# State-space layer on eight cores: norm, picking of a core's own columns and scan in one program stage, with PE picking and outputs of two passes together

## The diff under test

What it does, part by part:

- **No blocks of their own.** `norms`, `scan` and `ScanTables` go; `state_space` is one more set of engine programs in the first block, whose barrier now lies behind the GELU. Tiles are placed by hand, with one set for each of the four passes.
- **PE picks.** ACT makes eight matrices `pick_apart` (identity times one entry of `pick`) in `project_out`. PE multiplies them with the eight cores' columns and adds up in PSUM: `select_x` (64 matmuls of 130 columns, of which 24 lie ahead of the last square sum), `select_u` and `select_states` (8 matmuls of up to 272 columns each, per pass). ACT copies `x` and `u` out of PSUM, DVE reads the states there.
- **Loads begin per pass.** SP stores the two tiles of `h` that a pass needs, waits for these two and loads the pass's `U`. `G` of passes 0 and 1 and the tables of pass 0 are loaded in `project_out`.
- **Fewer short runs.** Tables lie in DRAM as one run for each partition; the decay row is no longer stored but filled in by ACT. The Toeplitz kernels are unfolded in DRAM during `diff_mixer`: 64 DRAM to DRAM transfers on GpSimd's queue (8 for each of the 8 parts, after a wait for the part's kernel stores); the scan then loads one run for each partition.
- **d in the kernel.** d * h is put into the Toeplitz kernel by one more small matmul for each pair in `ScanPrep` (identity, 32 columns, times `d_apart`, 16 columns); the own columns of h, and DVE's adding at the end, go.
- **Outputs of two passes together.** PE writes the 17 rows of four tiles (two of each of two passes) at partitions 0, 32, 64, 96 of the two banks `half`. ACT copies all four at once (2 copies), PE turns them with 8 transposes, ACT takes the GELU from PSUM (2 instructions and one for the two columns before).
- ACT loads the tables for Ln and Gelu ahead, by activations of one element (`out_idle`).

The core of the diff (waits on semaphores partly left out):

```diff
+def select_x(pe, p, env, n):
+    banks = (env["halves"][0][:, :], env["halves"][1][:, :], env["four"][:, 0:BANK])
+    ...
+    for k in range(k0, k1):
+        for c in (*range(1, CORES), 0):
+            ...
+            last = pe.matmul(banks[n][:, o + h0:o + W], p.apart[:, c, :], p.x1[:, k, c * OWN + h0 - HALO:(c + 1) * OWN],
+                             start=(c == 1), stop=(c == 0))
+    @block.sync
+        def inputs(r):
+            ...
+            for k in range(r * KT, (r + 1) * KT):
+                sp.wait_ge(*NA.after(f"shift{k}"))
+                sp.dma_start(env["h_d"][k * P:(k + 1) * P].rearrange("p n c -> p (n c)"), shifted[k // 4][:, k % 4, :]).then_inc(h_stored[r], 16)
+            sp.wait_ge(h_stored[r], 16 * KT)
+            for n in range(STEP):
+                sp.dma_start(U[r][n * GROUP_W:(n + 1) * GROUP_W, :, :], h[STEP - 1 - n]).then_inc(in_landed[r], 16)
+    @block.tensor
+        def select_states(r):
+            ...
+            for c in (*range(1, CORES), 0):
+                ...
+                last = pe.matmul(o[:, :, :, i0:WC], apart[:, c, :], st[:, :, :, c0:c0 + WC - i0], start=(c == 1), stop=(c == 0))
+        def place(half, s, i):
+            r, g = 2 * half + s // KT, s % KT * KD + i
+            return r, g, accY[i // 4][s * SLOT:s * SLOT + WC, i % 4 * P:(i % 4 + 1) * P]
+        ...
+        inputs(0)
+        select_u(0)
+        ...
+        inputs(1)
+        select_u(1)
+        pe.wait_ge(*NA.after("ln_w"))
+        select_states(0)
+        inputs(2)
+        select_u(2)
+        select_states(1)
+        inputs(3)
+        select_u(3)
+        select_states(2)
+        for half in range(2):
+            pe.wait_ge(out_landed[half], 16 * 4)
+            ...
+            for i in range(KD):
+                for s in range(SLOTS):
+                    from_u(half, s, i)
+                for part in range(2):
+                    for s in range(SLOTS):
+                        last = from_states(half, s, i, part)
+            last.then_inc(TY, 1)
+            turn_y(half)
+    @block.vector
+        for r in range(1, PASSES):
+            products(r)
+            back(r - 1)
+            scans(r)
+        back(PASSES - 1)
```

More of the change, by code:

```diff
@@ L54 @@
 TURNS = NSTEP + WC
+TAB_ALL, TAB_OWN = QPART * NSTEP, QPART * WC
+TAB = TAB_ALL + TAB_OWN
+PASS_TILES = 2 * QPAIRS * GROUP_W // P
 RING = 8
@@ L313, in build @@
                 project_out(nc, a, env, block)
[L315 to L330, removed]
+                state_space(nc, a, env, block)
+        sums.close()
+        second_tail(nc, a, {**env, "halo": pick[:, CORES:CORES + 1]}, xw, yw, out)
 class Modulation:
@@ L831, in __init__ @@
         self.bz = at("bbar_apart", 183, [P, 2, QPART, 2, GROUP_W])
+        self.same, self.d_apart = at("same_feature", 204.75, [P, GROUP_W]), at("d_apart", 204.8125, [P, 2, GROUP_W])
         self.pg = env["halves"][1][:, 2 * P:4 * P]
@@ L902, in pe_steps @@
                                 last = pe.matmul(o[0:2 * GROUP_W, :], self.bz[:, part, q, :, :].rearrange("p e h -> p (e h)"),
-                                                 self.ca[:, part, q * NQ:q * NQ + P], start=(part == 0), stop=(part == 1))
+                                                 self.ca[:, part, q * NQ:q * NQ + P], start=(part == 0), stop=False)
+                            last = pe.matmul(o[0:2 * GROUP_W, 0:GROUP_W], self.env["ident"][:, q * 2 * GROUP_W:(q + 1) * 2 * GROUP_W],
+                                             self.d_apart[:, r % 2, :], start=False, stop=True)
                         else:
@@ L916, in dve_steps @@
         dve.wait_ge(self.in_p, 32)
+        c.link(dve, dve.tensor_reduce(out=self.same[:, :], in_=self.env["ident"][:, :].rearrange("p (b h) -> p h b", h=GROUP_W),
+                                      op=ALU.add, axis=AX.X))
         c.ts(dve, bc[:, 3, :], bc[:, 3, :], -1.0, ALU.mult)
@@ L1019, in pool_program @@
                 pool.dma_start(k_d[:, q0:q0 + QPART, i, KPAD - P:], kp[i * GROUP_W:(i + 1) * GROUP_W, :, :]).then_inc(self.k_out, 16)
+            if not r:
+                pool.wait_ge(self.k_zeros, 32 * PREP_PARTS)
+            pool.wait_ge(self.k_out, 32 * (r + 1))
+            tz_d = part(env["tz_d"], r)[0].rearrange("p (g c) -> p g c", c=P)[:, 2 * q0:2 * (q0 + QPART), :]
+            kernel = k_d.rearrange("h q e c -> h (q e) c")[:, 2 * q0:2 * (q0 + QPART), :]
+            for n in range(STEP):
+                pool.dma_start(tz_d[n * GROUP_W:(n + 1) * GROUP_W], kernel[:, :, n * GROUP_W:n * GROUP_W + P]).then_inc(self.tz_out, 16)
         pool.wait_ge(self.ca_out, 16 * PREP_PARTS)
@@ L1022, in pool_program @@
             pool.wait_ge(out, 16 * PREP_PARTS)
-        pool.wait_ge(self.k_out, 32 * PREP_PARTS)
+        pool.wait_ge(self.tz_out, 16 * STEP * PREP_PARTS)
 class TurnTables:
@@ L1079, in pool_program @@
         for r in range(PREP_PARTS):
-            pool.wait_ge(*self.R.after("table", r))
             pool.wait_ge(*self.A.after("cos", r))
-            tab_d, q0 = self.env["tab_d"][r * QPART // QPAIRS], r * QPART % QPAIRS
-            pool.dma_start(tab_d[:, :, q0 * TURNS:(q0 + QPART) * TURNS], self.tab[:, :, :]).then_inc(self.out, 16)
+            parts = QPAIRS // QPART
+            pool.dma_start(self.env["tab_d"][r // parts][:, r % parts, :], self.tab[:, :, :].rearrange("p i c -> p (i c)")).then_inc(self.out, 16)
         pool.wait_ge(self.out, 16 * PREP_PARTS)
@@ L1101, in __init__ @@
         self.a, self.env = a, env
+        self.apart, self.idle = at("pick_apart", 184, [P, CORES, P]), at("out_idle", 151.96875, [P, 1])
+        self.picked, self.selected = sem("out_pick_apart"), sem("out_x_selected")
         self.x1 = env["x1"] = at("x1", X1_KIB, [P, KD, S])
@@ L1202, in _ @@
         next(loads)
-        sp.wait_ge(env["diff_gate"].mul, 2 * HEADS)
+        sp.wait_ge(stream.done, last_half)
         sp.dma_start(turns.step_no[:, :], a["step_no"]).then_inc(turns.landed, 16)
@@ L1240, in _ @@
         act.wait_ge(p.weighed, 2)
+        for c in range(CORES):
+            act.activation(p.apart[:, c, :], env["ident"][:, :], ACT.Copy, scale=env["pick"][:, c:c + 1]).then_inc(p.picked, 1)
         for t in range(KD):
@@ L1246, in _ @@
             next(side, None)
-        square(KD - 1)
         for _ in side:
             pass
+        act.activation(p.idle[:, :], eps[:, 0:1], ACT.Ln)
+        square(KD - 1)
     @block.vector
```

650 lines of the change are left out of this document (300 added, 350 removed).

## The program it belongs to

```python
def rms_norm(x, g):
    return x * lax.rsqrt(jnp.mean(x * x, axis=-1, keepdims=True) + RMS_EPS) * g

# first_block ends with rmsnorm(x, final_g); then, in the second block:
h = rms_norm(x, norm1_g) * (1.0 + sc1) + sh1          # 1024 positions x 1024 features
# s5_mixer: 64 groups of 16 features, 64 complex states each
u = h.reshape(bsz, seqlen, 64, 16)
bu = einsum(u, bbar)                                  # complex
state_t = abar * state_{t-1} + bu_t                   # scan over the 1024 positions
y = real(einsum(c, state)) + d * h
y = gelu(y)                                           # then y @ ssm_w_out, gated, and the rest
```

## Where the time went without the edit

| | |
|---|---|
| median of 3 runs | 1489.71 us |
| the profiled execution | 1495.54 us |
| its span (first to last instruction, slowest core, core 6) | 1493.7 us |
| spans of the eight cores | 1470.8 to 1493.7 us |
| PE busy / DVE busy / ACT busy / POOL busy, share of the span | 85% / 55% / 34% / 8% |
| DMA, mean over the span | 166 GB/s |

### One profiled run, no edit

One profiled execution on the slowest core, in us unless ns is written; L12 is line 12 of the kernel. 1 busy time (PEld: TensorE's weight loads), 2 busy tenths in 40 slices (PEclk: granted clock), 3 DMA queues, 4 the chain that ended last, 5 costly groups with the idle time before them and its releaser, 6 DMA issues. The chain is left out here.

```text
span 1493.7 us, 20042 instructions; the slowest of 8 cores (1470.8 to 1493.7 us)
## 1 busy us (share of the span) xinstructions
PE 1274.0 (85%) x7822; PEld 1070.8 (72%) x7822; DVE 826.2 (55%) x1634; ACT 512.4 (34%) x1008; POOL 124.2 (8%) x162
## 2 busy tenths in 40 slices
PE   5799998999877899999977999702567999999998
PEld 4677765777765667777655877502556999999997
DVE  3667854345774788787855656483974222053220
ACT  5622334455442245454655322142011211112111
POOL 0000000000002000100000000062650000000000
PEclk8999989899998999999998999955777999999999
DMA  7465740314655012121034755329995888888884
GB/s 228 135 191 170 217 139 17 109 60 141 208 178 177 31 60 61 64 73 61 33 109 140 242 188 188 108 105 189 228 204 148 255 297 285 290 291 284 294 286 161
DMA packets 105659, 248.03 MB, mean 166 GB/s; under 512 B 17878, under 2 KB 50518, under 8 KB 104408
## 3 DMA queue, kind: packets, MB, share of 16 engines
q1 hardware_dynamic: 98108, 221.29, 49.5%
q0 software_dynamic: 7456, 25.45, 4.8%
HBM read 220.73 MB, written 25.97 MB: 165 GB/s over the span
## 5 line engine op out<-in xcount | busy, mean ns | idle before, releaser
L230 PE MATMUL half<-hH,wH 128*128 128x512 f32 x576 | 241.6, 419 | 17.5 <-ACTq L590 5.2
L230 PE MATMUL half<-hH,wL 128*128 128x512 f32 x576 | 230.2, 400 | 0.0
L230 PE MATMUL half<-hL,wH 128*128 128x512 f32 x576 | 230.1, 399 | 0.0
L2566 PE MATMUL tail_acc<-tail_h,tail_ring 128*128 128x131 f32 (+1 forms) x1792 | 202.0, 274 | 0.0
L2566 PEld LDWEIGHTS tail_acc<-tail_h,tail_ring 128*128 128x128 f32 x1792 | 201.5, 190 | 0.0
L230 PEld LDWEIGHTS half<-hH,wH 128*128 128x128 f32 x576 | 111.9, 194 | 47.0 <-issue 21.8
L230 PEld LDWEIGHTS half<-hH,wL 128*128 128x128 f32 x576 | 111.3, 193 | 25.1
L230 PEld LDWEIGHTS half<-hL,wH 128*128 128x128 f32 x576 | 112.0, 194 | 22.3 <-issue 1.2
L2528 DVE TENSOR_TENSOR tail_scaled<-tail_acc,tail_rstd 128x131 f32<-128x131 f32 (+3 forms) x112 | 32.9, 294 | 126.0 <-PE tail_acc L2566 125.3
L2566 PE MATMUL tail_acc<-tail_g,tail_ring 128*128 128x128 f32 (+1 forms) x832 | 96.4, 275 | 0.0
L2566 PEld LDWEIGHTS tail_acc<-tail_g,tail_ring 128*128 128x128 f32 x832 | 94.7, 191 | 0.0
(11 more groups left out here) (380 smaller groups left out, 2315.6 us busy)
## 6 DMA issues: line engine op xcount, KB each, us to landing
tail_ring<-in_w_ffn_in SPq DMA_DIRECT2D x88, 512.0 KB, 4.8
y_mlstm<-in_w_ada SPq DMA_DIRECT2D x42, 512.0 KB, 6.3
w_stage<-in_w_in SPq DMA_DIRECT2D x36, 512.0 KB, 5.0
tail_ring<-in_w_ffn_out SPq DMA_DIRECT2D x32, 512.0 KB, 5.3
y_mem<-in_w_ada SPq DMA_DIRECT2D x30, 512.0 KB, 5.3
out_w_ada<-in_w_ada SPq DMA_DIRECT2D x24, 512.0 KB, 4.6
tail_ring<-in_conv_w_in SPq DMA_DIRECT2D x24, 512.0 KB, 4.7
tail_ring<-in_ssm_w_out SPq DMA_DIRECT2D x16, 512.0 KB, 7.6
```

The lines of the kernel that those rows point to most:

```text
L230: last = pe.matmul(bank(n, c0, c1), w[:, b, k * P:(k + 1) * P], s["rhs"](x, k)[:, c0:c1], start=(k == 0 and w is self.wH and x == 0), stop ...
L2566: last = pe.matmul(acc[t % NACC][:, s["c0"]:c1], ring[:, n % RING, j * P:(j + 1) * P], s["rhs"][:, k, s["c0"]:c1], start=(k == 0), stop=(k ...
```

## Forecast, written ahead of the run

Taken as bounds: a serial chain up to 1035 us, DMA traffic and DVE after it. 60 us gained on the path less 4 lost in preparation gave 56, so 1489.7 - 56 = 1434 us; own range 1424 to 1449.

## Measured

Faster: a run takes 3.4% less time than it did.

| | us |
|---|---|
| median of the runs, before / after | 1489.76 / 1442.67 |
| ratio of the two | 0.966, 95% interval 0.957 to 0.974: 51 us less (38 to 64) |
| the profiled executions | 1495.54 / 1435.07: 60.5 less |
| span of the slowest core | 1493.7 (core 6) / 1433.1 (core 1) |

The account below looks back on a forecast made before the run.

Parts of the forecast that it names:

- Up to Exp: Norm, up to the reciprocal root: last sum done at 967.6, Exp ended at 971.1 us instead of 979.8.
- First U and first increments: After the norm: scalings follow Exp, first U issued near 979, landed at 989.0, when the first increments start.
- The chain of loads: Scan passes: stores, wait, U, then G or tables; period about 16 us, all inputs of pass 3 at 1044.
- 46 us gained: Start of the scan: first increments at 989.0 instead of 1034.95 us.
- None of these last three is on the path: Loads for outputs' first half (end 1057), second half (1070) and the tail's first weights (1081) delay nothing.
- Outputs: End of the scan: 192 records a half at 0.042 us, 8 us; 5.2 with full overlap, 20.9 serial.
- full overlap: Rival, outputs: slots overlap fully and PE keeps the upper level; halves of 5.2, increments 3.71, time 1424; chance 0.16.
- Preparation: Preparation of the scan: 32 more small matmuls (64 records) on PE lose 4 us; GpSimd's 64 transfers delay nobody.
- Sum: Whole kernel: 60 us gained on the path less 4 in preparation, 56 us; tail at 1093.2, median 1434.
- PE becomes the bound: Rival, whole stretch: outputs neither overlap nor leave the lower level, a half takes 41 us, time 1500; chance 0.04.
- preparation is held up: Rival, preparation: DRAM to DRAM transfers hold GpSimd 2 us each, 40 us back over 8 parts, 1474; chance 0.05.
- slots don't overlap: Rival, outputs: 0.109 us a record, 13 us more in each half, both on the path, 1460; chance 0.14.

Follow-up runs that it names:

- the stores first: Changed kernel with SP storing all eight tiles of h before it asks for the first U: stretch 116.8 us against 121.9, ratio to the kernel before 0.956.
- one slot at a time: Changed kernel with PE doing all 48 output records of one slot before the next slot: stretch 150.3 us against 121.9, ratio to the kernel before 0.983.

## Looking back

### Why the prediction held, and where its steps did not

- **Up to Exp: right.** Forecast 971.1, measured 971.08, with the table load between Ln and Exp that the trace of before shows: 1.28 us at 968.73. The Trainium skill (ScalarE: Activation LUTs, Table sets) names a set with both functions; by it the load would be gone, and this trace does not agree.
- **First U and first increments: 2.4 us late.** First increments were forecast 21.4 us after the last sum and came 23.8 after it (median). The step that missed is that the scalings start with Exp's end: an instruction of the change, the zeroing, stands ahead of them and waits for a store (0.5 to 1 us in most cores, 3 in the slowest). U itself took 9.9 to 11.6 us, by core, instead of 9.8.
- **The chain of loads: right in size, wrong in worth.** U's issues are 15.5, 16.6 and 17.2 us apart (forecast 16), and pass 3's inputs are there at 1048.7 (1044). But the step "46 us gained", which gives the early first U its full worth, fails: with the stores first the increments start 10 us later and the tail 5 us earlier. These 10 us were worth nothing at the end, as the chain spent them on its waits for stores. (The other 34 us by which the increments start earlier than in the kernel before, 33.9 after the last sum instead of 67.5, no run took back.) What the runs that undid a part show to count are the long runs of the Toeplitz kernels (21 us) and the overlap of the outputs (28): prices in the changed kernel, where both are on the path, and not shares of the 64 us. That barriers and DVE's picking are gone from the norm only the traces show, as no run put them back.
- **"None of these last three is on the path": wrong, by a little.** The second half's loads landed at about 1075, not 1070, and PE's wait for them stands ahead of the picking of pass 3. Of its 5.3 us 1.4 are the load's, the rest DVE's scans, which stand behind DVE's wait for the first half; that one the sum contains. Both waits taken away were worth 4 us.
- **Outputs: mis-sized, on the good side.** 8 us a half was forecast between 5.2 and 20.9; 5.44 was measured at the upper level, 0.027 a record. The rule of the Trainium skill (TensorEngine Tiling (Array Packing), Tiling Modes), four column tiles at once, holds here in full. The second half took 6.9 and 7.0 on cores 1 and 2, where it began at the lower level after a wait, and the increments 5.0 to 6.5 instead of 3.71: the rival "full overlap" was right on the slots and not on the clock.
- **Preparation: mis-sized.** 4 us were forecast, some 2 at most were measured (0.03 a record; the unfolding costs nothing).
- **Sum: errors that cancel.** On core 1 the inputs of pass 3 came 4.7 us late, and from there to the tail it took 45.2 us instead of 49.2, mostly by the cheaper halves: the tail began at 1093.9 where 1093.2 was forecast. That this came out to a microsecond is luck in part. The median stretch became 63.8 us shorter where 59.7 were forecast. The forecast of 56 lies within the runs' interval (51 us, 38 to 64), and the profiled pair's 60.5 is 4 above it.

"PE becomes the bound" is refuted by every pass waiting for a load, "preparation is held up" by the 394 to 398 us of the piece before the projection, and "slots don't overlap" has its price in the run with one slot at a time: 28 us of stretch, where 26 were reckoned (from 8 us a half, not from 5.4).

### What to carry to other kernels

An earlier start of a chain is worth only what the chain can keep: before counting it, ask which resource is full from there on, and price the version that starts later and runs without waits between its loads. When a wait is long, look at what else was not yet ready: removing what ended it gains only the time back to the next cause (1.4 of 5.3 us here). A wait in an engine's program holds up everything behind it in the text, so set each one just ahead of the instruction that needs it. Matmuls with few output rows, set side by side in PSUM and taken in turn, cost a fraction of their price in a row.

### What the hardware did that was not expected

Matmuls of different column places overlap even when they are not neighbours: with the place changing every 2, 6 and 48 records a half of the outputs (192 records) took 5.44, 8.14 and 19.9 us. Why six in a row still overlap was not tried further. PE can also stand still for 0.5 to 3.6 us in the middle of a row of matmuls that wait for nothing the profile shows: at the same record on all eight cores, at another one when the program ahead of it was longer; and each time a packet of the queue for instructions had begun 2.3 to 2.9 us before the pause ended. That it is the loading of PE's program is a reading of these traces, which no run tested. And its clock can fall to the lower level in the middle of such a row (80 records at 0.53 on core 0, after 24 at 1.00), with waits of a few microseconds in the work before. By these two, work that was moved forward became slower: a half of the outputs took 9.0 us instead of 5.4 to 7.0.
